# Router fed from the centred, scaled tokens: the second norm step moved behind the routing's ranks

## The chip, the cores and the metric

One Trainium2 chip, one core in use. The metric is the device time of one execution in microseconds (us); for a single core that is the time of this core. All data is float32.

## The reference

Two post-norm layers. A layer has a mixer (sliding-window attention and a gated DeltaNet side by side, one input and one output projection) and a grouped mixture of experts. What matters here is what stands between the two: the first norm of the layer and the router.

```python
def layer_norm(x, g, b):
    mu = mean(x); xc = x - mu
    var = mean(xc * xc)
    return xc * rsqrt(var + 1e-5) * g + b

for l in range(DEPTH):                                  # DEPTH = 2, x is (256, 2048)
    mix = hybrid_mixer(x, ...)
    x = layer_norm(ALPHA * x + mix, ln1_g[l], ln1_b[l])
    ffn = grouped_moe(x, router_w, router_bias, w_gate[l], w_up[l], w_down[l])
    x = layer_norm(ALPHA * x + ffn, ln2_g[l], ln2_b[l])

def grouped_moe(t, router_w, router_bias, ...):
    scores = sigmoid(t @ router_w)                      # 16 experts in 4 groups of 4
    sel = scores + router_bias
    # the group with the largest sum of its two best sel, then its two best experts
    # gates = scores of the two, divided by their sum
    # out = sum over the chosen experts of gate * (silu(t @ w_gate) * (t @ w_up)) @ w_down
```

## The kernel before

The 256 tokens are two tiles t = 0 and 1 of 128 partitions. `x_nat` holds them with tokens on partitions and 2048 columns; `xT` (in `x_t`) holds them turned, in KC = 16 blocks of 128 columns. Each engine has its own instruction list, and semaphores (`Signal` objects, counted per layer) tie them together; the order within an engine is the order of the code.

**Between the mixer and the experts**, in each layer:

1. TensorE ends the output projection (`last_panel`, L1043), tile 0 first, then tile 1.
2. VectorE adds the residual (`add_panel`, L2283), takes the statistics of the last panel (`statistics`, L2273; `spread_of`, L2290) and runs `layer_norm(t)`: one instruction over all 2048 columns for (x - mean) * g into `ln_tmp` (L2297), the reciprocal of the root that ScalarE made (L1783, L2300), and four instructions, one for each quarter of the columns, for `ln_tmp` * rstd + b into `x_nat` (L2304, `ln_done`). These four also permute the columns, so that block c of `x_nat` holds the columns q * 16 + c. Tile 0 does all this while TensorE is still busy with tile 1.
3. TensorE turns `x_nat`, four blocks to a PSUM bank (`turn_x`, L877, groups g = 0 to 3 for tile 0, 4 to 7 for tile 1); ScalarE (L1636, g = 0 to 6) and VectorE (L1901, g = 7) copy the banks to `xT`.
4. TensorE multiplies the blocks with the router's weights (`router(t, g)`, L1372, 32 columns of the array at a time, four partial sums beside each other), ScalarE reads each tile's partial sums (L1793), and one small matmul a tile adds them (L1407) into bank 5 (`logit_done`). ScalarE takes exp(-logit) (L1796), and VectorE makes the sigmoid and a chain of small comparisons, the ranks (L2340 to L2370).
5. When the chosen experts are known (`member`), TensorE counts the tokens of each expert with five small matmuls (L1414 to L1418), VectorE makes the slots and the first selection matrix (`pick_pair`, L2385, `pick2_ready`), and TensorE gathers the tokens of the first pair of experts out of `x_nat` (`gather`, L1427, 64 matmuls into four banks b = 0 to 3).
6. VectorE goes on: flags (L2392), a running sum, and the number of pairs (L2412), after which it signals `moe_open`. TensorE waits for that behind the gather, reads two values from SBUF into registers (`value_load`), and starts the first pair's gate and up projections (L1536), then the down projection (L1581). Later VectorE signals `route_ready`.

Where TensorE would stand still, `spin(b, n)` issues n matmuls of 192 columns whose result nobody reads (L883): six and three of them in step 4's surroundings, thirteen behind L1407, four behind L1418.

**The weights** of the experts come in pieces of 1 MB over the SP queue. SP issues in the order of its code (`expert_piece`, L711), each piece behind a wait for the memory that it overwrites. In `first_pair` the pieces 14 and 15 (up projection, into `region_a`, where `ln_tmp` and the norm's parameters lie) wait for the eighth `ln_done`, and behind them 9 and 10 (into `x_t`) wait for `logit_done`:

```python
sp.wait_ge(ln_done.sem, ln_done.at(l, 8))
for n in (14, 15): expert_piece(...)
sp.wait_ge(logit_done.sem, logit_done.at(l, 1))
for n in (9, 10): expert_piece(...)
```

At the start of the kernel SP also loads the two vectors of the second norm as rows (L682, `ln2_rows`); TensorE turns them once into `ln2_cols`.

Of the kernel before, what the change touches and what calls it, by code (L numbers as in the profile page):

```python
# [82 lines left out]
def trunk(nc, x_in, positions, w_in, attn_sinks, conv_w, a_log, dt_bias, dn_norm_w, w_out, ln1_g, ln1_b,  # L83
# [89 lines left out]
    assert COLS_AT + 2 * depth * KC <= PANEL  # L173

    ctx = ExitStack()
    with ctx:
# [102 lines left out]
        ab_part = prob_flat[:, KC * 32:KC * 32 + T]  # L279
        logit_part = prob_flat[:, 0:2 * P].rearrange("p (t s) -> p t s", t=NT)  # L280
# [47 lines left out]
        b_rout = sb("b_rout", [P, n_exp])  # L328
        sinks = sb("sinks", [P, n_q])
# [19 lines left out]
        ln2_cols = sb("ln2_cols", [P, 2, depth, KC])  # L349
        ln2_rows = region_b[0:2 * depth * KC, 0:P]  # L350
# [52 lines left out]
        xt_act = signal("xt_act", 11)  # L403
        xt_dve = signal("xt_dve", 5)
# [71 lines left out]
        acc_ready = signal("acc_ready", 1)  # L476
        ln_done = signal("ln_done", 8)
        part_done = signal("part_done", 2)
# [56 lines left out]
        def lead_home(g):  # L535

            return lead_slot[LEAD_HOME[g]], lead_landed[LEAD_HOME[g]]
# [130 lines left out]
        def _(sp):  # L668
# [108 lines left out]
            for l in range(depth):  # L777
# [11 lines left out]
                for n, (i, j) in enumerate(ORDER):  # L789
# [8 lines left out]
                    if (i, j) == (1, 3):  # L798

                        sp.wait_ge(layer_open.sem, layer_open.at(l, 4))  # L800
                        sp.sem_inc(open_seen.sem, 1)
                        sp.dma_start(w_ab[:, :, :], w_in_v[bass.ds(l, 1), :, :, off_ab - 16:off_ab + 16]
                                     .rearrange("a p k n -> (a p) k n")).then_inc(small_loaded.sem, 16)
                        sp.dma_start(taps_nat[:, :], conv_w[bass.ds(l, 1)].rearrange("a w (c p) -> (a w c) p", p=P))\
                            .then_inc(small_loaded.sem, 16)
                        if l == 0:
                            sp.dma_start(b_rout[:, :], router_bias.partition_broadcast(P)).then_inc(rout_loaded.sem, 16)
                            sp.dma_start(w_rout[:, :, 0:n_exp], router_w.rearrange("(p k) e -> p k e", p=P))\
# [62 lines left out]
        def _(pe):  # L871
# [8 lines left out]
            def spin(b, n):  # L880

                for _ in range(n):
                    pe.matmul(bank[b][:, 0:192], ident[:, :], win_mask[:, 0:192], start=True, stop=True)  # L883
# [6 lines left out]
            for l in range(depth):  # L890
# [193 lines left out]
                if l == 0:  # L1084
                    pe.wait_ge(cols_loaded.sem, 32)
                    pe.transpose(bank[4][:, COLS_AT:COLS_AT + 2 * depth * KC], ln2_rows,
                                 ident[0:2 * depth * KC, 0:2 * depth * KC])
# [287 lines left out]

                for g in range(4):
                    pe.wait_ge(ln_done.sem, ln_done.at(l, g + 1))
                    turn_x(g, 1, bank[XT_BANKS[1][g]])
                spin(5, 6)
                if l == 0:  # L1380
                    pe.wait_ge(rout_loaded.sem, 32)
                for g in range(4):
                    pe.wait_ge(xt_act.sem, xt_act.at(l, 4 + g + 1))
                    m = router(0, g)
                m.then_inc(part_done.sem, 1)
                spin(5, 3)

                for g in range(4, 7):
                    pe.wait_ge(ln_done.sem, ln_done.at(l, g + 1))  # L1390
                    if g == 6:
                        pe.wait_ge(xt_act.sem, xt_act.at(l, 5))
                    turn_x(g, 1, bank[XT_BANKS[1][g]])
                pe.wait_ge(part_read.sem, part_read.at(l, 1))
                pe.wait_ge(xt_act.sem, xt_act.at(l, 9))
                router(1, 0)
                pe.wait_ge(ln_done.sem, ln_done.at(l, 8))
                turn_x(7, 1, bank[XT_BANKS[1][7]])
                for g in (1, 2):
                    pe.wait_ge(xt_act.sem, xt_act.at(l, 9 + g))  # L1400
                    router(1, g)
                pe.wait_ge(xt_dve.sem, xt_dve.at(l, 5))
                router(1, 3).then_inc(part_done.sem, 1)
# [17 lines left out]
                def gather():  # L1421

                    for b in range(4):
                        for j in range(4):
# [22 lines left out]
                gather()  # L1447
# [158 lines left out]
        def _(act):  # L1606
# [23 lines left out]
            for l in range(depth):  # L1630
# [150 lines left out]
                for t in range(NT):  # L1781
# [3 lines left out]
                for g in range(7):  # L1785
                    read_x(g, 1, bank[XT_BANKS[1][g]])
                    if g in (3, 6):

                        if g == 6:

                            act.activation(exp_zero[:, :], zero[:, :], ACT.Exp)
                        act.wait_ge(part_done.sem, part_done.at(l, g // 4 + 1))
                        act.activation(logit_part[:, g // 4, :], bank[4][:, g // 4 * P:(g // 4 + 1) * P], ACT.Copy)\  # L1793
                            .then_inc(part_read.sem, 1)
                act.wait_ge(logit_done.sem, logit_done.at(l, 1))
                act.activation(r[:, 0].rearrange("p t e -> p (t e)"), bank[5][:, 64:64 + NT * n_exp],  # L1796
                               ACT.Exp, scale=-1.0)\
                    .then_inc(logit_exp.sem, 1)
# [15 lines left out]
                def pair_turn(q, last, first=False):  # L1814
# [14 lines left out]
                    if first:  # L1829
                        act.wait_ge(gateup_done.sem, q * 2 + 2)  # L1830
                        for t in range(NT):
# [40 lines left out]
        def _(dve):  # L1872
# [22 lines left out]
            for l in range(depth):  # L1895
# [151 lines left out]
                if l == 0:  # L2047
                    dve.tensor_copy(ln2_cols[:, :, :, :].rearrange("p w l k -> p (w l k)"),
                                    bank[4][:, COLS_AT:COLS_AT + 2 * depth * KC]).then_inc(cols_read.sem, 1)
# [243 lines left out]
                def layer_norm(t):  # L2293

                    spread_of(0, t)
                    dve.wait_ge(ln1_loaded.sem, ln1_loaded.at(l, 32))
                    s.do(stt(out=ln_tmp, in0=x_nat[:, t, :], scalar=mean_var[:, t, 0:1], in1=ln1_par[:, 0, :],  # L2297
                             op0=ALU.subtract, op1=ALU.mult))
                    dve.wait_ge(ln_sqrt.sem, ln_sqrt.at(l, t + 1))
                    s.link(dve.reciprocal(ln_s[:, 1, t:t + 1], ln_s[:, 0, t:t + 1]))  # L2300
                    for g in range(4):
# [6 lines left out]
                            op0=ALU.mult, op1=ALU.add).then_inc(ln_done.sem, 1)  # L2308

# [18 lines left out]
                for t in range(NT):  # L2328
# [3 lines left out]
                    layer_norm(t)  # L2332
                dve.sem_inc(proj_read.sem, 1)
                read_x(7, 1, bank[XT_BANKS[1][7]])

                score, sel, rank, top, member, wsel = (r[:, i] for i in range(6))
                gate = r[:, 6]
                dve.wait_ge(logit_exp.sem, logit_exp.at(l, 1))
# [49 lines left out]
                pick_pair(0).then_inc(pick2_ready.sem, 1)  # L2389

# [173 lines left out]
```

## Time and profile before

| what | value |
|---|---|
| median of 3 runs | 1982.21 us (1981.42 to 1984.48) |
| profiled execution: its own time, its span | 1983.13 us, 1981.4 us |
| TensorE busy, of the span | 97% |
| VectorE, ScalarE, GpSimd busy | 35%, 16%, 6% |
| mean granted TensorE clock | 0.992 |
| bytes moved, mean rate | 539.26 MB, 272 GB/s |

### The profile page before, as it was taken

The numbers are of one execution on the slowest core, as the hardware profiler recorded it, in microseconds if no ns is written. First come the engines' busy times: TensorE is split into PE (matmuls) and PEld (weight loads), VectorE is DVE, ScalarE is ACT, GpSimd is POOL, SyncE is SP. The second block draws the span as 40 slices with busy tenths as digits, with TensorE's granted clock in tenths as the row PEclk, the third lists the DMA queues.
The fourth block names the chain that finished last, engine by engine and source line by source line (L and its number), as shares of the span: only waits on it lengthen the run. The fifth ranks groups of instructions, "written<-read, shape, count | busy, mean of one in ns | idle before, by whom it ended". The sixth has DMA issues, their size and how long they took to land.

```text
span 1981.4 us, 27146 instructions
## 1 busy us (share of the span) xinstructions
PE 1917.9 (97%) x11373; PEld 1193.1 (60%) x11373; DVE 693.9 (35%) x1393; ACT 311.3 (16%) x603; POOL 110.0 (6%) x182
## 2 busy tenths in 40 slices
PE   8999999999999999999899999999999999999996
PEld 7888886666644434444388888766666444434442
DVE  5444435553601111011383534445534011111015
ACT  1104120110131101111111231101102211101111
POOL 4000040013000000000000000300220000000001
PEclk9999999999999999999999999999999999999999
DMA  7433342227899999999944333412198999999997
GB/s 245 149 125 131 123 154 86 77 73 294 332 405 413 397 428 429 429 428 422 393 133 149 128 128 128 149 65 86 65 371 334 403 383 428 428 428 428 429 423 269
DMA packets 117714, 539.26 MB, mean 272 GB/s; under 512 B 13936, under 2 KB 18544, under 8 KB 84592
## 3 DMA queue, kind: packets, MB, share of 16 engines
q1 hardware_dynamic: 117616, 537.86, 68.9%
q8 instruction: 73, 1.20, 0.2%
q14 instruction: 25, 0.20, 0.0%
HBM read 535.73 MB, written 2.10 MB: 271 GB/s over the span
## 4 chain that ended last, share of the span: by engine, by line
PE 79%; DMA 15%; DVE 4%; issue 1%; ACT 0%; SPq 0%; DVEq 0%; ACTq 0%
PE bank L950 17%; PE bank L1536 14%; PE bank L961 9%; PE bank L1009 8%; PE bank L1581 8%; DMA region_b<-in_w_up_dram 6%; DMA x_t<-in_w_down_dram 5%; PE bank L1427 5%; PE bank L1280 3%; DMA x_t<-in_w_up_dram 3%; PE bank L1043 3%; PE bank L1485 1%; PE bank L877 1%; PE bank L1439 1%; PE bank L1441 1%
## 5 line engine op out<-in xcount | busy, mean ns | idle before, releaser
L950 PE MATMUL bank<-x_t,ring 128*128 128x256 f32 x1536 | 342.6, 382 | 0.0
L950 PEld LDWEIGHTS bank<-x_t,ring 128*128 128x128 f32 x1536 | 288.4, 190 | 48.8 <-issue 11.2
L2459 DVE TENSOR_TENSOR region_a<-bank,region_a 128x512 f32<-128x512 f32 x16 | 17.1, 1068 | 557.7 <-PE bank L1536 557.7
L1581 PE MATMUL bank<-ring,region_a 128*64 128x512 f32 x560 | 161.8, 594 | 1.7 <-DMA x_t<-in_w_down_dram 1.7
L1536 PE MATMUL bank<-region_b,prob_t 128*64 128x512 f32 x400 | 100.4, 638 | 23.4 <-DMA region_b<-in_w_up_dram 23.4
L1427 PEld LDWEIGHTS bank<-prob_t,x_nat 128*128 128x128 f32 x1024 | 115.5, 192 | 12.0 <-issue 11.4
L961 PE MATMUL bank<-ring,mix_acc 128*128 128x512 f32 x256 | 121.3, 604 | 1.4 <-ACT mix_acc L1776 1.4
L1427 PE MATMUL bank<-prob_t,x_nat 128*128 128x128 f32 x1024 | 118.6, 277 | 0.0
L1536 PE MATMUL bank<-region_b,region_a 128*64 128x512 f32 x480 | 113.3, 595 | 0.0
L1581 PEld LDWEIGHTS bank<-ring,region_a 128*64 128x64 f32 x560 | 50.3, 137 | 103.6 <-issue 92.8
L1536 PE MATMUL bank<-ring,prob_t 128*64 128x512 f32 x496 | 112.6, 592 | 0.0
L2473 DVE SCALAR_TENSOR_TENSOR y_lo<-bank,slot_gate,y_hi 128x512 fp32r<-128x512 f32 x64 | 48.1, 751 | 180.7 <-ACT y_hi L1838 176.3
L1536 PE MATMUL bank<-ring,region_a 128*64 128x512 f32 x288 | 106.2, 593 | 4.8 <-DMA x_t<-in_w_up_dram 4.7
L1009 PE MATMUL bank<-ring,x_t 128*128 128x256 f32 x416 | 100.7, 380 | 0.0
L645 POOL TENSOR_TENSOR ring<-ring 128x512 f32<-128x512 f32 x16 | 20.9, 1306 | 1344.9 <-DMA ring<-in_w_in_dram 997.2
L1536 PE MATMUL bank<-x_t,region_a 128*64 128x512 f32 x224 | 92.0, 594 | 0.0
L1536 PEld LDWEIGHTS bank<-region_b,prob_t 128*64 128x64 f32 x400 | 35.0, 146 | 87.9 <-issue 87.8
L1009 PEld LDWEIGHTS bank<-ring,x_t 128*128 128x128 f32 x416 | 78.2, 190 | 12.7 <-POOL ring L648 1.5
L1581 PE MATMUL bank<-x_t,region_a 128*64 128x512 f32 x192 | 84.6, 593 | 0.0
L1536 PEld LDWEIGHTS bank<-ring,prob_t 128*64 128x64 f32 x496 | 36.7, 137 | 68.5 <-issue 68.5
L1280 PEld LDWEIGHTS bank<-region_a 64*64 64x64 f32 x1920 | 59.1, 135 | 30.3 <-issue 30.3
L1536 PEld LDWEIGHTS bank<-region_b,region_a 128*64 128x64 f32 x480 | 35.3, 137 | 62.2 <-issue 60.5
(437 smaller groups left out, 2441.5 us busy)
## 6 DMA issues: line engine op xcount, KB each, us to landing
ring<-in_w_in_dram SPq DMA_DIRECT2D x80, 1024.0 KB, 5.0
ring<-in_w_down_dram SPq DMA_DIRECT2D x30, 2048.0 KB, 17.2
region_b<-in_w_gate_dram SPq DMA_DIRECT2D x20, 2048.0 KB, 16.8
ring<-in_w_gate_dram SPq DMA_DIRECT2D x20, 2048.0 KB, 16.1
region_b<-in_w_up_dram SPq DMA_DIRECT2D x20, 2048.0 KB, 12.9
ring<-in_w_out_dram SPq DMA_DIRECT2D x32, 1024.0 KB, 5.1
ring<-in_w_gate_dram SPq DMA_DIRECT2D x26, 1024.0 KB, 11.0
ring<-in_w_down_dram SPq DMA_DIRECT2D x22, 1024.0 KB, 14.0
```

The costliest lines, as they stand in the source:

```text
L645: pool.tensor_tensor(t1, b12, b11, ALU.subtract).then_inc(combined_ready.sem, 1)
L877: last = pe.transpose(dst[:, j * P:(j + 1) * P], src(j), ident[:, :])
L950: m = pe.matmul(b[c // 2][:, (c % 2) * T:(c % 2 + 1) * T], w[:, kk, c * P:(c + 1) * P], xT[:, k, :], start=(k == 0 and c % 2 == 0), stop=( ...
L961: m = pe.matmul(b[t][:, 0:width], lhs[:, k, t * P:(t + 1) * P], w[:, k if kind == "kv" else kk, 0:width], start=(k == 0), stop=(k == KC - 1))
L1009: mm = pe.matmul(o, lhs[:, a, :], rhs[:, a, :], start=(j == a == 0 and name in FIRST_IN_BANK), stop=(j == 3 and a == 1), skip_group_check= ...
L1043: m = pe.matmul(bank[PAIR_OF_BANKS[i][t]][:, :], mixT[:, k, t * P:(t + 1) * P], piece(n)[:, kk, :], start=(k == 0), stop=(k == KC - 1))
L1280: m = pe.matmul(out_of(t, h)[rows, :], lhs_of(t, h, rows), rhs_of(t, h, rows), start=True, stop=True)
L1427: m = pe.matmul(bank[GATHER_BANKS[b]][:, j * P:(j + 1) * P], x_nat[:, t, c * P:(c + 1) * P], pick2[:, t, :], start=(t == 0), stop=(t == NT ...
L1439: pe.matmul(bank[SCATTER_BANKS[n]][:, :], scat[:, t, :], y_hi[:, c * PANEL:(c + 1) * PANEL], start=True, stop=False)
L1536: m = pe.matmul(bank[2 + w][rows, :], xg_half[k // 8][:, k % 8 * P + rows.start:k % 8 * P + rows.stop], weights(n + e)[:, kk * PANEL:(kk + ...
L1581: m = pe.matmul(bank[4 + c][rows, :], hid_t[:, f, rows], weights(n + e)[:, c * PANEL:(c + 1) * PANEL], start=(f == 0), stop=(f == FC - 1))
L2473: stt(out=y_lo[:, cols], in0=bank[4 + c][:, :], scalar=slot_gate[:, 0:1], in1=y_hi[:, cols], op0=ALU.mult, op1=ALU.subtract).then_inc(y_re ...
```

## The change

- `layer_norm` is split. `scale_first(t, quarters)` writes (x - mean) * g in four instructions of 512 columns, each signalling `ln_scaled`; `invert_root(t)` is the reciprocal; `shift_first(t, quarters)` is the old second step.
- TensorE turns `ln_tmp` (the centred, scaled tokens, in their natural order of columns) in place of `x_nat`. The router's weights are loaded in the order that fits, "(k p) e" in place of "(p k) e".
- The logits are made whole afterwards: logit = rstd * (u . W) + b . W. The term b . W is the same for all tokens. TensorE makes it with 16 matmuls a layer (one column of `ln2_cols`, broadcast to 128, as weights; 16 columns of router weights moving), ahead of `router(0, g)`. VectorE copies it out of PSUM and makes the logits in two small instructions, and only then ScalarE takes the exponential.
- For tile 1, VectorE waits until TensorE has turned tile 0 (it shares `ln_tmp`), scales, copies the banks of g = 6 and 7, shifts quarter 0, and shifts quarters 1 to 3 only behind the first `pick_pair`. The first gather waits for each quarter.
- ScalarE reads the turned blocks ahead of the second root, and no longer g = 6. The table for Exp is asked for earlier.
- The spins of six and three go; those of thirteen and four stay.
- SP: pieces 9 and 10 are issued at `logit_done`, ahead of 14 and 15, which still wait for the eighth `ln_done`. A third row load (`ln1_b`) stands at the start.

```diff
-            for w, a in enumerate((ln2_g, ln2_b)):
+            for w, a in enumerate((ln2_g, ln2_b, ln1_b)):
...
+                sp.wait_ge(logit_done.sem, logit_done.at(l, 1))
+                for n in (9, 10):
+                    expert_piece(n, experts, lead_home(n))
                 sp.wait_ge(ln_done.sem, ln_done.at(l, 8))
                 for n in (14, 15):
-                    expert_piece(n, experts, lead_home(n))
-                sp.wait_ge(logit_done.sem, logit_done.at(l, 1))
-                for n in (9, 10):
                     expert_piece(n, experts, lead_home(n))
...
+                def turn_scaled(g):
+                    pe.wait_ge(ln_scaled.sem, ln_scaled.at(l, g + 1))
+                    c = 4 * (g % 4)
+                    transposes(g, lambda j: ln_tmp[:, (c + j) * P:(c + j + 1) * P], bank[XT_BANKS[1][g]])\
+                        .then_inc(xt_done.sem, 1)
                 for g in range(4):
-                    pe.wait_ge(ln_done.sem, ln_done.at(l, g + 1))
-                    turn_x(g, 1, bank[XT_BANKS[1][g]])
-                spin(5, 6)
+                    turn_scaled(g)
...
+                for k in range(KC):
+                    pe.matmul(bank[5][:, SHIFT_AT:SHIFT_AT + n_exp], ln2_cols[:, 2, l, k:k + 1].to_broadcast([P, P]),
+                              w_rout[:, k, 0:n_exp], start=(k == 0), stop=(k == KC - 1))
                 for g in range(4):
                     pe.wait_ge(xt_act.sem, xt_act.at(l, 4 + g + 1))
                     m = router(0, g)
                 m.then_inc(part_done.sem, 1)
-                spin(5, 3)
-                for g in range(4, 7):
...
+                for g in range(4, 8):
+                    if g >= 6:
+                        pe.wait_ge(xt_act.sem, xt_act.at(l, g - 1))
+                    turn_scaled(g)
                 pe.wait_ge(part_read.sem, part_read.at(l, 1))
...
+                for g in range(4):
+                    taken = (xt_act, xt_dve)[g // 2]
+                    pe.wait_ge(taken.sem, taken.at(l, (9, 5)[g // 2] + g % 2))
+                    m = router(1, g)
+                m.then_inc(part_done.sem, 1)
...
-                gather()
+                gather(first=True)      # bank b waits for ln_done 4 + b + 1
...
+                dve.wait_ge(xt_done.sem, xt_done.at(l, 12))
+                dve.wait_ge(ln_done.sem, ln_done.at(l, 4))
+                scale_first(1, range(4))
+                invert_root(1)
+                for g in (6, 7):
+                    read_x(g, 1, bank[XT_BANKS[1][g]])
+                dve.wait_ge(ln_scaled.sem, ln_scaled.at(l, 8))
+                shift_first(1, (0,))
...
+                dve.wait_ge(logit_done.sem, logit_done.at(l, 1))
+                s.link(dve.tensor_copy(logit_shift[:, :], bank[5][:, SHIFT_AT:SHIFT_AT + n_exp]))
+                for t in range(NT):
+                    m = stt(out=r[:, 0, t, :], in0=bank[5][:, 64 + t * n_exp:64 + (t + 1) * n_exp],
+                            scalar=ln_s[:, 1, t:t + 1], in1=logit_shift[:, :], op0=ALU.mult, op1=ALU.add)
...
                 pick_pair(0).then_inc(pick2_ready.sem, 1)
+                shift_first(1, range(1, 4))
```

## Rows read from the trace of the kernel before

**Rows 1.** The page: span, busiest engine, and the chain that ended last, by engine.
```profile
span 1981.4 us, 27146 instructions
...
PE 1917.9 (97%) x11373; PEld 1193.1 (60%) x11373; DVE 693.9 (35%) x1393; ACT 311.3 (16%) x603; POOL 110.0 (6%) x182
...
PE 79%; DMA 15%; DVE 4%; issue 1%; ACT 0%; SPq 0%; DVEq 0%; ACTq 0%
```

**Rows 2.** The chain between mixer and experts, both layers: start us, us, what.
```profile
480.80 27.48 PE bank L1043 x64
...
510.05 2.35 DVE region_a L2297
...
517.23 0.70 DVE x_t L1901
...
518.80 0.41 PE bank L1407 x2
...
519.23 0.20 ACT r L1796
...
526.28 7.41 PE bank L1427 x64
533.69 27.64 PE bank L1536 x128
...
1507.65 7.41 PE bank L1427 x64
```

**Rows 3.** Busy time by stretch: us, five engines, granted clock, DMA share, GB/s.
```profile
512.00:514.00 2.00, 2.00 (x39) 1.78 (x39) 1.96 (x4) 0.57 (x2) 0.00 (x0) 1.00 1.00 418
...
530.00:535.00 5.00, 5.00 (x42) 4.02 (x42) 4.66 (x12) 1.79 (x3) 0.00 (x0) 1.00 0.01 3
...
716.00:720.00 4.00, 1.30 (x6) 0.53 (x6) 0.00 (x0) 0.00 (x0) 0.00 (x0) 0.89 0.99 422
```

**Rows 4.** Timeline of TensorE behind the output projection, layer 0.
```profile
508.10 1.91 PE L877 MATMUL bank<-ident,x_nat 128*128 128x128 f32 x16
509.85 2.12 PE L883 MATMUL bank<-win_mask,ident 128*128 128x192 f32 x12
511.89 1.08 PE L1372 MATMUL bank<-x_t,w_rout 128*32 128x128 f32 x32
512.90 1.24 PE L883 MATMUL bank<-win_mask,ident 128*128 128x192 f32 x6
```

**Rows 5.** The chain again: small matmuls in a row, start us, us, what.
```profile
524.19 0.22 PE bank L1416 x2
...
728.08 0.34 PE bank L1551 x4
```

**Rows 6.** Timeline of VectorE, layer 0.
```profile
508.30 0.69 DVE L2283 SCALAR_TENSOR_TENSOR x_nat<-x_nat,bank 128x512 f32<-128x512 f32 x1 [5.59 <-PE bank L1043]
...
512.51 3.97 DVE L2304 SCALAR_TENSOR_TENSOR x_nat<-region_a,ln_s 128x512 f32<-128x512 f32 x4
...
526.14 0.33 DVE L2392 TENSOR_SCALAR flags<-bank 128x16 f32<-128x16 f32 x3
...
529.64 0.15 DVE L2412 CAST pairs<-ext 128x1 int32<-128x1 f32 x1
```

**Rows 7.** Timeline of the SP queue's issues.
```profile
7.33 1.55 SPq L682 DMA_DIRECT2D region_b<-in_ln_b_dram  x1
...
516.51 0.81 SPq L711 DMA_DIRECT2D region_a<-in_w_up_dram  x2
519.23 0.80 SPq L711 DMA_DIRECT2D x_t<-in_w_up_dram  x2
537.31 3.76 SPq L711 DMA_DIRECT2D region_b<-in_w_down_dram  x3
...
967.25 0.63 SPq L853 DMA_DIRECT2D region_cd<-in_ln_b_dram  x1
968.57 10.30 SPq L674 DMA_DIRECT2D region_b<-in_w_in_dram  x4
```

More of the change, by code:

```diff
@@ L348, in trunk @@
         mean_var = sb("mean_var", [P, NT, 2])
[L349 to L350 removed]
+        ln2_cols = sb("ln2_cols", [P, 3, depth, KC])
+        ln2_rows = region_b[0:3 * depth * KC, 0:P]
         ln_s = sb("ln_s", [P, 3, NT])
@@ L402, in trunk @@
         xt_done = signal("xt_done", 16)
-        xt_act = signal("xt_act", 11)
-        xt_dve = signal("xt_dve", 5)
+        xt_act = signal("xt_act", 10)
+        xt_dve = signal("xt_dve", 6)
         proj_done = signal("proj_done", 2 * len(PLAIN))
@@ L476, in trunk @@
         acc_ready = signal("acc_ready", 1)
+        ln_scaled = signal("ln_scaled", 8)
         ln_done = signal("ln_done", 8)
+        logit_ready = signal("logit_ready", 1)
         part_done = signal("part_done", 2)
@@ L882, in spin @@
                 for _ in range(n):
-                    pe.matmul(bank[b][:, 0:192], ident[:, :], win_mask[:, 0:192], start=True, stop=True)
+                    pe.matmul(bank[b][:, 320:512], ident[:, :], win_mask[:, 0:192], start=True, stop=True)
             def turn_x(g, rnd, dst):
@@ L1084, in _ @@
                 if l == 0:
-                    pe.wait_ge(cols_loaded.sem, 32)
-                    pe.transpose(bank[4][:, COLS_AT:COLS_AT + 2 * depth * KC], ln2_rows,
-                                 ident[0:2 * depth * KC, 0:2 * depth * KC])
+                    pe.wait_ge(cols_loaded.sem, 48)
+                    pe.transpose(bank[4][:, COLS_AT:COLS_AT + 3 * depth * KC], ln2_rows,
+                                 ident[0:3 * depth * KC, 0:3 * depth * KC])
                 pe.transpose(bank[4][:, TAPS_AT:TAPS_AT + taps_nat.shape[0]], taps_nat[:, :],
@@ L1419, in _, with gather @@
                     .then_inc(rank_done.sem, 1)
-                def gather():
+                def gather(first=False):
                     for b in range(4):
+                        if first:
+                            pe.wait_ge(ln_done.sem, ln_done.at(l, 4 + b + 1))
                         for j in range(4):
@@ L1780, in _, with first_root @@
                 copy_first(3)
-                for t in range(NT):
+                def first_root(t):
                     act.wait_ge(var_ready.sem, var_ready.at(l, t + 1))
@@ L1784, in _, with read_part @@
                         .then_inc(ln_sqrt.sem, 1)
-                for g in range(7):
-                    read_x(g, 1, bank[XT_BANKS[1][g]])
[L1787 to L1798, printed above, removed]
+                def read_part(t):
+                    act.wait_ge(part_done.sem, part_done.at(l, t + 1))
+                    act.activation(logit_part[:, t, :], bank[4][:, t * P:(t + 1) * P], ACT.Copy).then_inc(part_read.sem, 1)
+                first_root(0)
+                for g in range(4):
+                    read_x(g, 1, bank[XT_BANKS[1][g]])
+                first_root(1)
+                act.activation(exp_zero[:, :], zero[:, :], ACT.Exp)
+                read_part(0)
+                for g in (4, 5):
+                    read_x(g, 1, bank[XT_BANKS[1][g]])
+                read_part(1)
+                act.wait_ge(logit_ready.sem, logit_ready.at(l, 1))
+                act.activation(r[:, 0], r[:, 0], ACT.Exp, scale=-1.0).then_inc(logit_exp.sem, 1)
                 act.sem_inc(scat_ready.sem, 1)
@@ L2048, in _ @@
                     dve.tensor_copy(ln2_cols[:, :, :, :].rearrange("p w l k -> p (w l k)"),
-                                    bank[4][:, COLS_AT:COLS_AT + 2 * depth * KC]).then_inc(cols_read.sem, 1)
+                                    bank[4][:, COLS_AT:COLS_AT + 3 * depth * KC]).then_inc(cols_read.sem, 1)
                 s.sync()
@@ L2291, in spread_of, with scale_first, shift_first @@
                     dve.wait_ge(var_ready.sem, var_ready.at(l, n + t + 1))
[L2293 to L2301, printed above, removed]
+                def scale_first(t, quarters):
+                    for g in quarters:
+                        cols = slice(g * D // 4, (g + 1) * D // 4)
+                        stt(out=ln_tmp[:, cols], in0=x_nat[:, t, cols], scalar=mean_var[:, t, 0:1], in1=ln1_par[:, 0, cols],
+                            op0=ALU.subtract, op1=ALU.mult).then_inc(ln_scaled.sem, 1)
+                def shift_first(t, quarters):
+                    for g in quarters:
                         cols = slice(g * D // 4, (g + 1) * D // 4)
```

40 lines of the change are left out of this document (23 added, 17 removed).

## The prediction

> **What bounds the kernel now.** I read the page first: of 1981.4 us TensorE is busy 97%, and the chain that ended last lies on TensorE for 79% and on transfers for 15% [rows 1]. So there is no engine to relieve; a change is worth what it takes off the chain where it stands. The chain in order of time gives the place: the output projection ends at 480.80 + 27.48 = 508.28, the first gather begins at 526.28, and the pair's first projection follows it at 533.69 without a gap [rows 2]. These 18.0 us are a serial passage: VectorE's norm of tile 1, turning, copying, router, logits, ranks. Layer 1 repeats the pattern, with its gather at 1507.65. So whatever the change saves or costs there counts twice, if it is not given back by the weight loads. It is not: the transfers come to rest at 530 to 535 (DMA share 0.01 [rows 3]) and start again with the piece that SP issues at 537.31, when TensorE has read its memory [rows 7]. The later stretches that wait for transfers hang on that restart, so a shift of up to some 7 us (530 to 537) is passed on whole, in both directions.
>
> **The passage as it is.** From the last statistics the chain is: VectorE scales all of tile 1, 2.35 us from 510.05; shifts by quarters, 3.97 us for four from 512.51 [rows 6]; TensorE turns each quarter; the last copy (g = 7) begins at 517.23 and takes 0.70; the last router part, ScalarE's read, the sums at 518.80 (0.41), the exponential at 519.23 (0.20) [rows 2]. VectorE is what ends last until 517.23; TensorE fills its time with spins.
>
> **The change, part by part.**
>
> *The second norm step off the path.* TensorE may turn tile 1 once it is scaled. Four instructions of 512 columns in place of one of 2048: the residual addition of this size takes 0.69 [rows 6], so 4 x 0.65 (ends overlap) = 2.6 against 2.35; the last quarter stands at about 512.7. The wait for tile 0's turning costs nothing: the sixteen transposes from 508.10 end at 510.01 [rows 4], and VectorE comes at 510.05 [rows 2]. By VectorE alone the last copy could begin about 3.5 us earlier. But TensorE has become the later one.
>
> *TensorE's list.* Sixteen transposes occupy it from 508.10 to 509.85, 1.75 us, and the router's tile 0 from 511.89 to 512.90, 1.0 us [rows 4]. Between them come the sixteen matmuls for b . W where six spins were (2.12 us), and the three spins behind the router go. A float32 matmul of 16 columns with full weights takes 0.22 in a row of its like [rows 5], so 16 x 0.22 = 3.5 us. The transposes of tile 1 now stand behind the router's tile 0: 509.75 + 3.5 + 1.0 = 514.3. Their third group ends at 514.3 + 12/16 x 1.75 + 0.2 (one matmul's run beyond its place in the row, 1.91 against 1.75) = 515.8, the fourth at 516.2. VectorE copies g = 6 from 515.8 to 516.5 and g = 7 from 516.5 to 517.2. Before, the latter began at 517.23: **0.7 us earlier**, and the rest of the router follows as before. Bounds of this: with 0.17 a matmul, as the pairs with two columns take (0.34 for two, [rows 5]), it is 0.8 earlier still; with 0.30 (two records one behind the other, nothing overlapped) it is 1.3 later. I take 0.22, the row of the same shape.
>
> *The logits made afterwards.* ScalarE read bank 5 directly. Now VectorE copies b . W (some 0.16: three small reads of PSUM take 0.33 with overlap [rows 6]), waits for its own result, makes two small instructions (some 0.25, by the same row) and signals; a signal takes 0.02 (519.21 to 519.23, [rows 2]) and there are four ends and starts of that kind: **0.5 us later**. Quarter 0's shift, about 1.0 us from 517.2, ends at 518.3, before the sums stand at 518.5, so it is covered; without cover it would cost its 1.0. The root and the Exp table lie on ScalarE between tile 0's copies and the first partial sums, under the sixteen matmuls.
>
> *Quarters 1 to 3 behind the first selection.* The gather takes 1.85 us a bank (7.41 / 4) and VectorE 0.96 a quarter, so each quarter is there before its bank. But VectorE's list moves by 3 x 0.96 = 2.9: the number of pairs, written at 529.64 + 0.15 = 529.8, comes at 532.7 relative to an unmoved gather, which ends at 533.69. TensorE waits for it and then reads two values into registers before L1536. The spare time falls from 3.9 to 1.0 us. What the reads cost no row of TensorE shows. From below: nothing, as L1536 follows at once. From above: they fit into 3.9. The nearest row is SP's: between the end of its issue at 967.25 + 0.63 = 967.88 and the next at 968.57 lie one such read, arithmetic and a passed wait, 0.69 us [rows 7]. Two would be 1.4, hence a stall of at most 0.4; part of the 0.69 is not the read, so I take **0.2 us later**. Upper bound 2.9, if the reads need all of the 3.9. Behind it, ScalarE waits for `route_ready` with the first SiLU; that is needed some 14 us into L1536, and VectorE's 2.9 fit.
>
> The Trainium skill ("Runtime: NRT & Kernel Launch", section "Instruction fetch mechanics") puts loading a register at about 200 ns, for another memory than this one; by that two are an estimated 0.4 us and there is no stall, and no run here shows it. The sum would be 0.2 a layer lower.
>
> *SP.* Pieces 9 and 10 go out at `logit_done`; 14 and 15, before at 516.51, now wait for the last quarter, about 529.2. They fall into the rest of the transfers (530 to 535) and are needed in the last quarter of the up projection, some 24 us after 533.69. Free; the cover is that rest. The third row load at the start holds SP's list by about as long as its neighbour, 1.55 us at 7.33 [rows 7], while the transfers have the tokens and the first weights still queued. I take nothing, and 1.55 once as the bound. The other layout of the router's weights is read 480 us after its load.
>
> *Sum.* -0.7 + 0.5 + 0.2 = 0 a layer, 0 in all. The profiled execution took 1983.13 with its span of 1981.4, 0.9 above the median; the change is applied to the median: **1982 us**.
>
> **The rivals.**
>
> - *The clock falls (slower).* Between 509.75 and 513.3 TensorE would do nothing but 16-column matmuls, where spins of 192 columns were. At 512 to 514 the granted clock is 1.00; it fell where TensorE waited, to 0.89 at 716 to 720 with 1.30 of 4 us busy [rows 3]. Against it: the weight loads keep the engine occupied, and the spins behind the sums run as before. For it: no row shows 3.5 us with so few columns. If the clock falls to 1.2 GHz for what follows, the router (1.0), the transposes (1.65) and the remaining router and sums (some 0.9) take twice as long: 3.5 us a layer, 7 in all, **1989**. It decides from 2 us a layer on. The Trainium skill ("TensorE: Matmul & The Clock Gate", section "Part 1: The HAM clock gate") says that the clock is given by how busy the array has lately been; whether such matmuls count as busy no row shows. Chance 0.11.
> - *The pair count comes late (slower).* The register reads need most of the 3.9 us: up to 2.9 a layer, **1987**. For it: they are on the sequencer of another engine than SP's. Against: SP's 0.69. Chance 0.07.
> - *The sixteen matmuls cost half (faster).* If equal weights in every column load faster, 0.11 in place of 0.22, TensorE gains another 1.75 a layer; VectorE's 512.7 still leaves it room. **1978**, at the edge. Against it: the load counts columns in every row of this shape. Chance 0.08.
> - *The path is shorter but nothing shows.* This is the forecast itself: a long step leaves the path and a matmul chain and VectorE's small steps take its place. Chance 0.74, own range 1979.5 to 1985.
>
> **How the numbers follow.** Within 0.2% (4 us) is about what a measurement of this kernel can tell from no change. Forecast 0.74; faster rival 0.08, half of it beyond the edge, to which 0.04 of the forecast's low bound (0.8 more a layer, with no stall) is added: 0.08 faster. Slower: 0.11 + 0.07, with 0.02 for both small costs at their upper bound, less the late-count cases that stay under 2 us a layer (0.03): 0.17. The rest, 0.75, within. The range 1979 to 1987 leaves out the clock's case and half of the fast one, and takes in the bounds 1.3 and 0.4 a layer.
>
> **What would show it.** Right: the span between the end of L1043 and the first gather matmul stays at 17.5 to 18.5 us; the sixteen new matmuls run about 3.5 us, with tile 1's transposes right behind the router; `ln_tmp`'s last quarter is ready well before; L1536 begins within 0.4 us of the gather's end. Wrong: a granted clock under 1.00 between 513 and 526; a gap in front of L1536; matmuls of b . W far from 0.22; or a wait of TensorE for pieces 14 and 15.

## The result: 4.4 us slower, and the profile after

The kernel before takes 1982.17 us (median), the changed one 1986.62 us: the ratio is 1.0022, 95% interval 1.0016 to 1.0028. That is 4.4 us or 0.22% **slower**, where no change was forecast. The time lies within the predicted range, at its upper end, but the sum of 0 was wrong, and the direction with it. (One of the kernel before's 20 executions took 3322.87 us; the median hardly feels it.)

The page after; the rows answer to [rows 1]:

```profile
span 1987.0 us, 27233 instructions
...
PE 1921.8 (97%) x11401; PEld 1201.1 (60%) x11401; DVE 698.5 (35%) x1413; ACT 310.1 (16%) x601; POOL 110.8 (6%) x182
```

The page says nothing of the cause: TensorE is busy for the same 97%. (This profiled execution took 1988.69, 2.1 above the median of its kernel and the longest of its 20, so what is read from it adds up to more than 4.4.) The place of the change has to be read. The chain of waits of the changed kernel, in order of time: start us, us, what.

```profile
507.09 1.75 PE bank L881 x16
508.84 3.48 PE bank L1393 x32
512.32 1.86 PE bank L1376 x32
514.18 2.20 PE bank L881 x12
...
516.47 1.30 DVE x_t L1912 x2
...
517.81 0.47 PE bank L1376 x8
...
518.63 0.41 PE bank L1413 x2
...
519.69 0.24 ACT r L1808
...
526.84 7.43 PE bank L1435 x64
...
534.90 27.70 PE bank L1544 x128
```

L881 is the transposes, L1393 the new matmuls for b . W, L1376 the router, L1435 the gather, L1544 the pair's first projection. Three things are to be seen beside [rows 2] and [rows 4].

1. From the end of the output projection to the first gather it now takes 526.84 - 507.09 = 19.75 us, where it took 18.0. The new matmuls are as long as forecast (3.48). But the router's 32 instructions behind them take 1.86, and took 1.0 in [rows 4]; the transposes behind these take 2.20 for twelve, which is the pace of 2.9 for sixteen against 1.75.
2. Between the gather's end at 534.27 and the first projection lies a gap of 0.63 us that was not there.
3. In layer 1 it is worse. The same chain there:

```profile
1490.63 1.75 PE bank L881 x16
1492.37 3.90 PE bank L1393 x32
1496.27 1.87 PE bank L1376 x32
1498.14 3.61 PE bank L881 x16
...
1511.56 7.41 PE bank L1435 x64
1518.97 0.54 issue
1519.51 27.71 PE bank L1544 x128
...
1549.84 15.64 PE bank L1589 x64
```

The passage takes 1511.56 - 1490.63 = 20.93 us, the gap 0.54, and the first down projection of the layer (L1589) 15.64, where it took 13.95 before. The router (1.87 against 1.0) and the sixteen transposes (3.61 against 1.75) take about twice as long for the same instructions, and that is what half the clock looks like. Busy time by stretch, after; the third column from the end is the granted clock, and the first row of [rows 3] is its counterpart:

```profile
510.00:512.00 2.00, 2.00 (x20) 2.00 (x19) 1.87 (x4) 1.31 (x2) 0.00 (x0) 1.00 1.00 418
512.00:514.00 2.00, 2.00 (x35) 1.60 (x34) 0.00 (x0) 0.00 (x0) 0.00 (x0) 0.55 1.00 418
514.00:516.00 2.00, 2.00 (x15) 1.89 (x12) 0.00 (x0) 0.91 (x3) 0.00 (x0) 0.59 1.01 422
516.00:518.00 2.00, 1.83 (x40) 1.25 (x38) 1.53 (x3) 0.56 (x1) 0.00 (x0) 1.00 0.58 242
...
1498.00:1500.00 2.00, 2.00 (x13) 1.93 (x10) 0.00 (x0) 0.87 (x2) 0.00 (x0) 0.50 1.01 414
...
1550.00:1552.00 2.00, 2.00 (x6) 0.63 (x8) 0.00 (x0) 2.00 (x2) 0.00 (x0) 0.50 1.03 430
```

Read in stretches of half a microsecond, TensorE ran at the lower level, 1.2 GHz, from about 512.2 to 515.6, behind 3.5 us in which both its matmul row and its weight loads are shown busy for 2.00 of 2.00 us. In layer 1 it did so from about 1495.3, while the new matmuls still ran, to about 1502.1. The bill of the profiled execution: passages +1.75 and +2.9, gaps +0.6 and +0.5, the down projection +1.7, together 7.5; about 1.2 come back because the passage of layer 0 began earlier (507.09 against 508.28). It varies by that much among the runs below without an edit ahead of it (506.6 to 507.9). The rest to the 5.6 between the spans is spread thinly.

The other 19 executions have no trace, only a mean granted clock, and it points, weakly, the same way: the fastest of the 20, 1983.54 us, shows 0.992, which is what most executions of the kernel before show, and the other 19, all 1985.8 us or more, show 0.988 to 0.991.

### The profile page after: what moved, and what is told of

It reads as the page before. It is cut to its first block, busy times and chain, and to the rows that moved or that the text cites. A ratio compares the mean times of both kernels' runs of the same rounds, so it can differ in the third digit from the quotient of the medians.

```text
span 1987.0 us, 27233 instructions
## 1 busy us (share of the span) xinstructions
PE 1921.8 (97%) x11401; PEld 1201.1 (60%) x11401; DVE 698.5 (35%) x1413; ACT 310.1 (16%) x601; POOL 110.8 (6%) x182
## 4 chain that ended last, share of the span: by engine, by line
PE 82%; DMA 13%; DVE 4%; issue 1%; ACT 0%; SPq 0%; DVEq 0%; ACTq 0%
PE bank L954 17%; PE bank L1544 16%; PE bank L965 9%; PE bank L1013 8%; PE bank L1589 8%; DMA x_t<-in_w_down_dram 6%; PE bank L1435 5%; DMA region_b<-in_w_up_dram 4%; PE bank L1284 3%; PE bank L1047 3%; DMA x_t<-in_w_up_dram 2%; PE bank L881 2%; PE bank L1493 1%; PE bank L1447 1%; PE bank L1449 1%
## 5 line engine op out<-in xcount | busy, mean ns | idle before, releaser
L1589 PE MATMUL bank<-ring,region_a 128*64 128x512 f32 x560 | 162.0, 595 | 2.6 <-DMA x_t<-in_w_down_dram 2.6
L1435 PEld LDWEIGHTS bank<-prob_t,x_nat 128*128 128x128 f32 x1024 | 115.5, 192 | 12.0 <-issue 11.4
L1544 PE MATMUL bank<-region_b,prob_t 128*64 128x512 f32 x400 | 99.2, 631 | 22.8 <-DMA region_b<-in_w_up_dram 22.8
L1435 PE MATMUL bank<-prob_t,x_nat 128*128 128x128 f32 x1024 | 118.6, 277 | 0.0
L1544 PE MATMUL bank<-region_b,region_a 128*64 128x512 f32 x480 | 113.2, 595 | 1.2 <-ACT prob_t L1817 0.6
L1589 PEld LDWEIGHTS bank<-ring,region_a 128*64 128x64 f32 x560 | 50.1, 137 | 104.4 <-issue 93.5
L1544 PE MATMUL bank<-ring,prob_t 128*64 128x512 f32 x496 | 112.6, 592 | 0.0
L1544 PE MATMUL bank<-ring,region_a 128*64 128x512 f32 x288 | 106.2, 594 | 5.2 <-DMA x_t<-in_w_up_dram 5.2
L1544 PE MATMUL bank<-x_t,region_a 128*64 128x512 f32 x224 | 91.9, 594 | 0.0
L1544 PEld LDWEIGHTS bank<-region_b,prob_t 128*64 128x64 f32 x400 | 34.6, 145 | 86.3 <-issue 86.2
L1589 PE MATMUL bank<-x_t,region_a 128*64 128x512 f32 x192 | 84.6, 594 | 0.0
L1544 PEld LDWEIGHTS bank<-ring,prob_t 128*64 128x64 f32 x496 | 37.2, 137 | 68.0 <-issue 68.0
L1544 PEld LDWEIGHTS bank<-region_b,region_a 128*64 128x64 f32 x480 | 35.6, 137 | 63.0 <-issue 61.6
```

What stands on the lines that cost most here:

```text
L1435: m = pe.matmul(bank[GATHER_BANKS[b]][:, j * P:(j + 1) * P], x_nat[:, t, c * P:(c + 1) * P], pick2[:, t, :], start=(t == 0), stop=(t == NT ...
L1544: m = pe.matmul(bank[2 + w][rows, :], xg_half[k // 8][:, k % 8 * P + rows.start:k % 8 * P + rows.stop], weights(n + e)[:, kk * PANEL:(kk + ...
L1589: m = pe.matmul(bank[4 + c][rows, :], hid_t[:, f, rows], weights(n + e)[:, c * PANEL:(c + 1) * PANEL], start=(f == 0), stop=(f == FC - 1))
```

## The experiments

The first theory: the 16-column matmuls let the clock fall (the clock rival of the prediction), and the late pair count adds its gap. Its rivals: the clock falls because the spins are gone, whatever stands in their place; the new order of the instructions costs the time by itself; the pieces that SP issues later do. L1393 and the spins can be edited alone, which tells these apart.

| run | edit | median us | ratio to before, 95% | passage, layers 0 and 1 | gap, layers 0 and 1 |
|---|---|---|---|---|---|
| before | | 1982.17 | | 18.0, 18.0 | 0, 0 |
| after | | 1986.62 | 1.0022 (1.0016 to 1.0028) | 19.75, 20.93 | 0.63, 0.54 |
| e1_wide | after, b . W in 112 columns | 1983.46 | 1.0010 (1.0001 to 1.0020) | 18.25, 18.26 | 0.67, 0.56 |
| e2_narrow_spins | before, spins of 16 columns | 1984.99 | 1.0015 (1.0006 to 1.0025) | 19.4, 20.5 | 0, 0 |
| e3_late_count | before, pair count late | 1984.82 | 1.0014 (1.0005 to 1.0023) | 18.0, 18.0 | 0.98, 0.84 |
| e4_cheap | after, b . W with operands exchanged | 1978.01 | 0.9980 (0.9971 to 0.9989) | 15.56, 15.56 | 0.65, 0.54 |
| e5_pool | e4, half the shift on GpSimd | 1983.90 | 1.0009 (0.9999 to 1.0018) | 18.6, 18.4 | 0, 0 |
| e6_no_spins | before without these spins | 1985.26 | 1.0015 (1.0006 to 1.0025) | 18.0, 18.65 | 0, 0 |
| e7_sp | before, pieces 9 and 10 ahead of 14 and 15, third row load | 1982.11 | 0.9999 (0.9990 to 1.0008) | 18.0, 18.0 | 0, 0 |
| e8_two_early | e4, two quarters shifted early | 1976.86 | 0.9973 (0.9963 to 0.9983) | 15.64, 15.62 | 0, 0 |
| e9_cheap_again | e4 once more | 1978.00 | 0.9977 (0.9968 to 0.9987) | 15.56, 15.56 | 0.65, 0.54 |

The passage is the time from the end of the output projection to the first gather, the gap the one between the gather's end and the first projection, both from the profiled execution, one for each kernel. The ratios are taken to executions of the kernel before beside the run (median 1982.05 to 1982.17).

### e1_wide: the same list, with more columns moved

```
-  w_rout[:, k, 0:n_exp]                       # 16 columns
+  bc(w_rout[:, k, 0:n_exp], 1, 7)             # the 16 columns seven times: 112
```

> The changed kernel with the sixteen matmuls of b . W moving 112 columns instead of 16 (the same 16 router columns seven times over; only the first 16 results are used). Their weights are loaded as before, so each should still take 0.22 us. Clock theory (few columns in a row let TensorE's clock fall, and it is this that costs the time): the granted clock stays at 1.00 behind them, the router's tile 0 takes 1.0 us again and not 1.9, end of the output projection to first gather is 17.8 to 18.3 us in both layers (19.75 and 20.93 in the changed kernel), and the median falls by 4 to 6 us from 1986.6. Rival (TensorE's own list and the late pair count cost it, whatever the clock): no change within 1 us.

The chain, and below it the stretches:

```profile
506.99 1.75 PE bank L881 x16
508.73 3.56 PE bank L1393 x32
512.29 1.01 PE bank L1376 x32
513.30 1.47 PE bank L881 x12
...
514.87 1.30 DVE x_t L1913 x2
...
525.24 7.43 PE bank L1436 x64
```

```profile
512.00:514.00 2.00, 2.00 (x42) 1.69 (x42) 0.00 (x0) 0.35 (x2) 0.00 (x0) 1.00 1.02 426
514.00:516.00 2.00, 2.00 (x35) 1.50 (x33) 1.13 (x2) 1.01 (x2) 0.00 (x0) 1.00 1.01 422
```

Seven times the columns cost the new matmuls next to nothing (3.56 against 3.48), so the columns moved are not what their time goes by here. The clock stays at 1.00, the router is back at 1.01, and 3.2 us of the 4.4 are gone, where 4 to 6 were expected. The intervals of the two ratios still touch (1.0016 to 1.0028 and 1.0001 to 1.0020), so the size 3.2 is rough; that the cause is in these sixteen matmuls rests as much on the passages, 1.5 and 2.7 us shorter. The new order of the instructions and SP are ruled out as the main cause, for both are as in the changed kernel.

### e2_narrow_spins: the kernel before, with few columns

```
-  spin(5, 6)                                  # 192 columns each
+  for _ in range(10):
+      pe.matmul(bank[5][:, 0:16], ident[:, :], win_mask[:, 0:16], start=True, stop=True)
-  spin(5, 3)                                  # and six of 16 columns here
```

> The kernel before, with its six and three spins of 192 columns replaced by ten and six matmuls of 16 columns, which take about the same time (2.2 and 1.3 us). Nothing else of the change is in it. Clock theory: the granted clock falls below 1.00 somewhere between 512 and 520 us and again in layer 1, and the time rises by 1 to 6 us. Rival (the fall belongs to something else in the changed kernel's list): clock 1.00 and 1982 us. If 2.2 us of narrow work is too short for a fall, the clock stays up here too, and the length of the stretch is what is left to test.

Spins as long as before, in the old kernel, and nothing else. Its stretches:

```profile
512.00:514.00 2.00, 2.00 (x38) 1.80 (x31) 1.97 (x4) 0.28 (x1) 0.00 (x0) 0.90 0.99 414
514.00:516.00 2.00, 2.00 (x11) 2.00 (x12) 2.00 (x3) 0.41 (x1) 0.00 (x0) 0.50 1.01 422
516.00:518.00 2.00, 2.00 (x18) 1.43 (x17) 0.05 (x1) 1.52 (x4) 0.00 (x0) 0.74 1.06 426
```

The clock falls, without any part of the change. It falls within the second group of narrow matmuls, about 0.8 us into it (0.4 in layer 1), with the first group of 2.14 us and the router of 1.0 ahead of that. The passages grow by 1.4 and 2.5 us, the median by 2.8.

### e3_late_count: the pair count alone

```
+  for n in range(4):                          # behind the first selection, result unused
+      s.link(stt(out=region_a[:, 1024:1536], in0=region_a[:, 0:512], scalar=ln_s[:, 1, 1:2],
+                 in1=region_a[:, 512:1024], op0=ALU.mult, op1=ALU.add))
```

> The kernel before, with four instructions on VectorE behind the first selection (2.8 us in all, results unused), which delay the number of pairs by about as much as the three shifts of the change. Nothing else. Theory of the late count: the first projection begins 0.5 to 0.9 us behind the gather's end in each layer instead of at once (0.63 and 0.54 in the changed kernel), and the time rises by 1.0 to 1.8 us. Rival (the gap in the changed kernel has another cause, as its waits for quarters): no gap, 1982 us.

The timeline of VectorE in this run (the pair count is what TensorE waits for), and the chain:

```profile
531.36 0.14 DVE L2415 CAST pairs<-ext 128x1 int32<-128x1 f32 x1
```

```profile
532.29 0.61 ACT prob_t L1807
533.25 27.70 PE bank L1536 x128
```

The count is written at 531.36 + 0.14 = 531.50, and TensorE starts at 533.25, 1.75 us later; between lie the signal and two register reads. The page puts the gap down to ScalarE's copy, but that ends at 532.90, too early to be it; in the changed kernel's layer 1 the projection begins at 1519.51, before the copy has ended (1519.01 + 0.60). In the changed kernel the same distance is 1.72 (533.04 + 0.14 to 534.90). The passages stay at 18.0, so the gaps of 0.98 and 0.84 are all that this edit costs in the profile; the median rises by 2.65, with an interval from 1 to 4.6 us. That is more than the 1.0 to 1.8 expected, and what is above the gaps is not explained.

### e6_no_spins and e7_sp: the rivals

```
-  spin(5, 6)
-  spin(5, 3)
```

> The kernel before with the six and three spins of 192 columns left out and nothing in their place, so TensorE waits there. If it is activity in wide matmuls that holds the clock, the waits of some 0.7 to 2 us between turning, router and turning let it fall about as the narrow matmuls did (0.50 to 0.9 in 512 to 520) and the time rises by 1 to 3 us. Rival (short waits do not matter, only long stretches of narrow work): clock 1.00 and 1982 us.

This costs 3.2 us, just above the 1 to 3 expected, though in the profiled execution, the fastest of its ten, the clock held in layer 0 and fell only in layer 1. Layer 1's stretches:

```profile
1492.00:1494.00 2.00, 1.17 (x24) 0.36 (x23) 1.96 (x4) 1.09 (x3) 0.00 (x0) 1.00 1.02 426
1494.00:1496.00 2.00, 1.81 (x8) 1.40 (x8) 2.00 (x4) 0.60 (x1) 0.00 (x0) 0.56 1.02 426
```

So without the spins the clock falls here too, and by the medians sixteen matmuls of 16 columns in their place held it no better than nothing at all does (after 1986.62, of which the gaps make 1.2, against 1985.26).

```
-  sp.wait_ge(ln_done.sem, ln_done.at(l, 8))   # ahead of pieces 14, 15, then 9, 10
+  sp.wait_ge(rank_done.sem, rank_done.at(l, 1))   # pieces 9, 10 first, then this, then 14, 15
+  for w, a in enumerate((ln2_g, ln2_b, ln1_b)):   # third row load at the start
```

> The kernel before with only the load side of the change: the third row load at the start, and pieces 9 and 10 ahead of 14 and 15, which now wait for the counts of tokens (some 10 us later than before). Prediction's reading (both are covered by the rest of the transfers and cost nothing): 1981.5 to 1983. Rival (part of the loss comes from the load side): over 1983.

The load side costs nothing: 1982.11. The run delays pieces 14 and 15 less than the change does, though: they go out at 524.50, and at 529.73 in the changed kernel. The changed kernel's own trace points to those 5 us being covered too: its first projection runs its 27.70 us (27.64 before) without a wait, and SP's next issue, at 538.58, comes 3.7 us after that projection's start, as before (3.6).

### e4_cheap and e9_cheap_again: b . W with the operands exchanged

W becomes the loaded operand, 32 columns, and the norm's b moves in four columns. Four groups of partial sums are added up by one more matmul behind tile 0's router, once VectorE has copied four columns.

```
-  pe.matmul(bank[5][:, SHIFT_AT:SHIFT_AT + n_exp], ln2_cols[:, 2, l, k:k + 1].to_broadcast([P, P]),
-            w_rout[:, k, 0:n_exp], start=(k == 0), stop=(k == KC - 1))
+  a = k % 4
+  m = pe.matmul(bank[5][32 * a:32 * a + 32, 288:292], w_rout[:, k, :],
+                ln2_cols[:, 2, l, k:k + 1].to_broadcast([P, 4]), start=(k < 4), stop=(k >= KC - 4))
...
+  pe.matmul(bank[5][:, SHIFT_AT:SHIFT_AT + n_exp], shift_col[:, 0:1].to_broadcast([P, P]),
+            sum_groups[:, :], start=True, stop=True)
```

> The changed kernel with b . W made in another way: the router's weights as the loaded operand, 32 columns of the array at a time as in the router, and b (broadcast to 4 columns) moving; VectorE copies 4 columns, and one more matmul adds the four partial sums and spreads them over the tokens. TensorE spends under 1 us on it in place of 3.5, in time in which it waits for ScalarE's copies. If TensorE's list was what kept the shorter norm from showing: the last router part ends about 2.5 us earlier than in e1, end of projection to gather is 15 to 16 us a layer, and the time is 1976 to 1979 us, under both kernels. If the narrow work alone counts for the clock and not its length, it falls here too (0.50 to 0.8 in 512 to 520) and half of that is lost. If the later stages gave the time back: 1981 or more with the shorter passage in the trace.

> The same kernel as e4, beside e8 on one chip. If e4's gain was no chance of its clock: 1977.5 to 1978.5, granted clock 1.00 from 506 to 530 and around the same place in layer 1.

The chain of e4_cheap (L1397 is b . W, L1413 the matmul that adds the groups up, L884 the transposes, L1379 the router):

```profile
507.21 1.75 PE bank L884 x16
508.96 0.36 PE bank L1397 x32
509.32 0.92 PE bank L1379 x32
...
513.27 0.33 PE bank L1413 x2
...
522.77 7.43 PE bank L1444 x64
```

b . W takes 0.36 us, not 3.5, the clock is 1.00 (though these matmuls move only 4 columns each, they are over at once), and the passage is 15.56 us in both layers, 2.7 less than in e1_wide. This is the gain that the change's first part holds, and that its own matmul list hid. The kernel is 4.2 us faster than before, and was so again in the second run.

### e5_pool: the last two quarters of the shift on GpSimd

```
+  pool.wait_ge(ln_scaled.sem, ln_scaled.at(l, 9))
+  for g in (2, 3):                            # these leave VectorE's list
+      s.link(pool.tensor_tensor(out, src, ln_s[:, 1:2, 1:2].to_broadcast([P, P, 4]), ALU.mult))
+      pool.tensor_tensor(out, out, ln1_par[...], ALU.add).then_inc(pool_shifted.sem, 1)
```

> The kernel with the cheap b . W (e4) and, in addition, quarters 2 and 3 of tile 1's shift on GpSimd (a multiplication and an addition each, as soon as the tile is scaled), so that only quarter 1 stands on VectorE between the first selection and the pair count. Theory of the late count: the count comes some 4.6 us behind the selection in place of 6.5, the register reads (1.7 us) end under the gather (7.4 us), and the first projection follows the gather at once; 0.6 us a layer less than e4, so 1976.5 to 1977. Rival (the reads are late for another reason, or GpSimd and VectorE slow each other where they run side by side): the gap stays, or VectorE's small steps in 512 to 518 lengthen and the time is 1978 or more.

The gap is gone, as foreseen, but 5.9 us are lost against e4_cheap. It is the rival that came true. VectorE's timeline in e5_pool, with one row of GpSimd's (POOL) between:

```profile
512.81 2.42 DVE L2340 SCALAR_TENSOR_TENSOR x_nat<-region_a,ln_s 128x512 f32<-128x512 f32 x1
...
516.13 1.52 POOL L671 TENSOR_TENSOR x_nat<-x_nat,region_a 128x512 f32<-128x512 f32 x1
516.25 0.35 DVE L2407 RECIPROCAL r<-r 128x32 f32<-128x32 f32 x1
516.64 1.06 DVE L2408 TENSOR_TENSOR r<-r,b_rout 128x32 f32<-128x32 f32 x1
```

The first and the last of them in e4_cheap, with GpSimd idle:

```profile
513.34 1.13 DVE L2325 SCALAR_TENSOR_TENSOR x_nat<-region_a,ln_s 128x512 f32<-128x512 f32 x1
...
516.56 0.19 DVE L2392 TENSOR_TENSOR r<-r,b_rout 128x32 f32<-128x32 f32 x1
```

The selection ended later, TensorE ran out of spins and waited, and the clock fell behind the wait. In layer 0 each of the two cost the passage about 1.5 us: the first count of tokens (L1440) began 14.4 us after the output projection and not 12.9, and the four spins behind the counts took 2.75 us and not 1.40. TensorE's timeline and the stretch:

```profile
521.02 0.40 PE L1440 MATMUL bank<-r,tri_strict 128*128 128x16 f32 x2 [2.34 <-DVE r L2430]
```

```profile
522.00:524.00 2.00, 2.00 (x8) 2.00 (x8) 1.28 (x7) 0.00 (x0) 0.00 (x0) 0.50 0.10 41
```

### e8_two_early: two quarters ahead of the logits

TensorE no longer sets the end of the copying, so ScalarE can take one more copy and VectorE one more quarter while it waits.

```
-  for g in (4, 5):                            # ScalarE's copies of tile 1
+  for g in (4, 5, 6):
+  shift_first(1, (1,))                        # VectorE, behind its one copy (g = 7)
-  shift_first(1, range(1, 4))                 # behind the selection
+  shift_first(1, range(2, 4))
```

> The cheap b . W (e4), with ScalarE copying g = 6 again, so that VectorE shifts quarter 0 of tile 1 while it waits for g = 7, and quarter 1 while it waits for the logits; only quarters 2 and 3 stand behind the first selection. No GpSimd. The pair count comes about 1 us earlier behind the selection (5.5 in place of 6.5 us); with 1.7 us for the register reads that is 7.2, just under the gather's 7.4, so the gap of 0.6 us a layer closes. Against it, the copy of g = 7 may begin up to 0.4 later. Theory: 0.2 to 0.5 us a layer less than e4, so 1977 to 1978, gap under 0.1. Rival: the gain is eaten by the later copy, 1978 to 1979 with no gap.

The chain:

```profile
523.24 7.41 PE bank L1444 x64
530.65 27.64 PE bank L1553 x128
```

No gap: the pair count stands 2.0 us before TensorE needs it. With 1976.86 us this is the fastest version, 5.2 us (0.27%) faster than before; its interval overlaps that of e9_cheap_again, which was 1.1 us slower on the same chip.

## Why the prediction was wrong, point by point

**The step that failed** is one that the sum put at nothing: that the clock stays at 1.00 behind sixteen matmuls of 16 columns. It stood there only as the rival *The clock falls*, which got 0.11 and was what happened. The forecast rested on "the weight loads keep the engine occupied": they did, by the busy row, and the clock fell all the same. That 1986.62 still lies in the range is luck: the range was said to leave the clock's case out. e1_wide (more columns, clock 1.00, 3.2 us less) and e2_narrow_spins (fewer columns in the old kernel, clock down, 2.8 us more) show it from both sides. The rule of the Trainium skill that stood beside this rival ("TensorE: Matmul & The Clock Gate", "Part 1: The HAM clock gate": the clock goes by how busy the array has lately been) gives the fall only if its "busy" is not the profile's: both busy rows were full, 2.00 of 2.00 us, ahead of the fall. The rival's price, 3.5 us a layer, was too high: against e1_wide the passages lost 1.5 and 2.7 us in the profiled executions. It counted everything to the end of the sums as halved and all of it as lost. In layer 0 the clock was back from about 515.6. In layer 1 it stayed down to about 1502.1, but the sums and part of the last router part came after that, and the slower turning used up time in which the chain of e1_wide stands on VectorE's copies: from the end of tile 0's router to the end of the last router part it took 4.9 us against 3.4, 1.5 more.

**The pair count** was the second term that was off. It was put at 0.2 a layer, with reads of at most 1.4 us for two; from the count's write to the first matmul it took 1.72 and 1.61 us, and the stall was 0.6 and 0.5. SP's one read of 0.69, doubled, was too short a model; how the 1.7 divides into the signal, the reads and TensorE's start was not separated. e3_late_count shows the distance (1.75) and e8_two_early that the gap goes when the count is early. The 200 ns for a register of the Trainium skill ("Runtime: NRT & Kernel Launch", "Instruction fetch mechanics"), by which there would have been no stall, are given there for loads that the runtime puts ahead of a kernel, and the stall was there.

**The term of -0.7** came out near its size once the clock was left alone. From the end of the output projection the sums began at 518.80 - 508.28 = 10.52 us before and at 517.04 - 506.99 = 10.05 in e1_wide: 0.5 earlier. With the fallen clock they began at 11.54, or 1.0 later. 0.22 for each b . W matmul was right (3.48 / 16).

**The logits afterwards**: from the start of the sums to the exponential 0.43 us before, 1.06 after; 0.6 against the 0.5 foreseen. From the exponential to the first gather another 0.1 was added (7.05 before, 7.15 in e1_wide), for which the sum had no term. The sum also started the new matmuls at 509.75 where its own row gives 509.85, which changes nothing.

**SP and the weight loads** at nothing were right (e7_sp), and so was that TensorE had become the later of the two: VectorE's last scaled quarter stood at 509.06 + 2.74 = 511.80 (VectorE's timeline after, below), 2.4 us before TensorE began to turn tile 1 at 514.18 (1.6 in e1_wide, at the full clock), and e4_cheap collected that.

```profile
509.06 2.74 DVE L2308 SCALAR_TENSOR_TENSOR region_a<-x_nat,mean_var,region_a 128x512 f32<-128x512 f32 x4 [0.21 <-DVE mean_var L2301]
```

So of the 4.4 us, 3.2 are the clock's (after against e1_wide) and the remaining 1.3 are the gaps (1.2 in the profile) and the passage itself, +0.25 a layer, less what varies. The second fall, at layer 1's first down projection, stays open. It is there in after, e5_pool and e6_no_spins (15.64 to 15.65 us) and not in e1_wide, e2_narrow_spins, e3_late_count and e4_cheap (13.95 each); e2_narrow_spins had the earlier fall without it. TensorE waits just ahead of it in all of them, and for as long in before as in after (0.5 us, then 0.7 of work, then 0.8), so the length of these waits is not what tips it; what does was not isolated.

## What to carry to other kernels

A matmul that is put where filling work was must not be judged by the time it occupies the engine alone: look at the granted clock of the stretch behind it. Here sixteen matmuls that moved 16 columns were followed by the lower clock. Widening the moved operand to 112 columns cost almost nothing (3.56 against 3.48 us) and the clock stayed up, and exchanging the operands, so that the short vector moves and the narrow matrix is loaded, was better still (0.36 us). When a step leaves the critical path, look for what it is now in front of: here a number that another engine reads into registers, with 1.7 us between write and use. And GpSimd was no free place for vector work beside a chain of small VectorE instructions (5.9 us lost).

## What was not expected of the hardware

- The lower clock came after 3.5 us of 16-column float32 matmuls with weight loads back to back in layer 0, and 2.9 us into them in layer 1, with the engine shown as busy for 2.00 of 2.00 us. In e6_no_spins, layer 0, TensorE was busy for only half of 508 to 512 and the clock stayed at 1.00:

```profile
508.00:512.00 4.00, 2.02 (x37) 0.77 (x34) 3.88 (x7) 2.52 (x6) 0.00 (x0) 1.00 1.01 418
```

  In layer 1 of the same execution it was busy for 2.24 of 1490 to 1494, and the clock fell at about 1494.2. The busy row of the page doesn't tell when the clock holds.
- While GpSimd ran two-operand instructions, a VectorE instruction of 512 columns took 2.42 us in place of 1.13 and one of 32 columns 1.06 in place of 0.19. The Trainium skill ("SBUF — State Buffer", "SBUF: two separate sides") says that the two engines take turns on one port pair, each for a whole instruction, where VectorE has two inputs in SBUF; the trace agrees. GpSimd's last instruction ends at 516.13 + 1.52 = 517.65, and VectorE's addition with two inputs in SBUF, from 516.64, at 517.70; the reciprocal ahead of it, with one input, takes its usual 0.35 beside the same GpSimd instruction.
- From VectorE's write of a count to TensorE's first matmul behind two register reads it took 1.61 to 1.75 us wherever TensorE had to wait for it: in both layers of after, e1_wide, e3_late_count, e4_cheap and e9_cheap_again (1.72 to 1.75 in layer 0, 1.61 or 1.62 in layer 1).
